# Value products of two mixers as plain float32 in column halves, a sixteenth pair slot for expert weights, and the last normed tile scaled on GpSimd

**Profiler page.** The page is one execution under the profiler, slowest core; times in us unless marked ns, Lnnn a source line. Parts: engine busy times, 40 slices in busy tenths (PEclk is TensorE's granted clock), DMA queues, the critical chain, the costliest instruction groups (busy, mean ns, idle before and its releaser), DMA issues.

```text
span 2144.8 us, 26954 instructions
## 1 busy us (share of the span) xinstructions
PE 1879.2 (88%) x10524; PEld 1502.3 (70%) x10524; DVE 1014.5 (47%) x1990; ACT 782.6 (36%) x1447; POOL 381.0 (18%) x427
## 2 busy tenths in 40 slices
PE   6979969898798771699889999999899989999997
PEld 5868747677454440578778888787787778888785
DVE  4448666564230105487744433233687554433234
ACT  3232246411243322456534323212666443332211
POOL 0024035300122214024101211000124001110001
PEclk9989979998799996799899999999999899999998
DMA  4333300255899993111033333232211033333231
GB/s 144 88 101 89 118 1 2 79 194 214 322 387 395 397 384 135 39 50 60 21 98 109 98 98 99 81 97 88 69 60 50 20 98 118 99 98 99 89 99 49
DMA packets 134887, 264.46 MB, mean 123 GB/s; under 512 B 11616, under 2 KB 92128, under 8 KB 122464
## 3 DMA queue, kind: packets, MB, share of 16 engines
q1 hardware_dynamic: 116320, 228.35, 31.0%
q10 hardware_dynamic: 13312, 25.90, 3.5%
q0 software_dynamic: 5120, 8.40, 1.2%
HBM read 254.22 MB, written 16.78 MB: 126 GB/s over the span
## 4 chain that ended last, share of the span: by engine, by line
PE 53%; DMA 8%; DVE 7%; ACT 4%; issue 2%; POOL 1%; PEld 1%; PEldq 0%; ACTq 0%; POOLq 0%; DVEq 0%; SPq 0%
PE b L500 15%; PE b L501 14%; PE b L502 14%; DMA m<-in_w_gate_up 6%; PE b L1940 3%; ACT m L613 2%; DMA m<-in_w_down 1%; PE b L2465 1%; PE b L1965 1%; PE b L2451 1%; DVE m L2661 1%; PE b L2485 1%; PE b L2486 1%; DVE m L486 1%; PE b L2487 1%
## 5 line engine op out<-in xcount | busy, mean ns | idle before, releaser
L500 PE MATMUL b<-m,m 128*128 128x512 f32 (+3 forms) x2060 | 787.8, 382 | 80.4 <-DVE m L486 32.2
L501 PE MATMUL b<-m,m 128*128 128x512 f32 (+3 forms) x2060 | 779.0, 378 | 0.0
L502 PE MATMUL b<-m,m 128*128 128x512 f32 (+3 forms) x2060 | 777.7, 378 | 0.0
L486 DVE TENSOR_TENSOR m<-m,m 128x1024 fp32r<-128x1024 f32 (+1 forms) x212 | 279.7, 1326 | 520.9 <-ACT m L476 520.7
L500 PEld LDWEIGHTS b<-m,m 128*128 128x128 f32 x2060 | 396.7, 193 | 155.1 <-issue 33.6
L502 PEld LDWEIGHTS b<-m,m 128*128 128x128 f32 x2060 | 396.7, 193 | 68.7
L501 PEld LDWEIGHTS b<-m,m 128*128 128x128 f32 x2060 | 397.5, 193 | 65.5
L476 ACT ACTIVATE m<-m 128x1024 fp32r<-128x1024 f32 (+1 forms) x236 | 245.7, 1048 | 534.9 <-PE b L502 489.6
L1940 PE MATMUL b<-m,m 128*64 128x256 f32 x1024 | 126.4, 390 | 29.2 <-DMA m<-in_w_gate_up 27.5
L2910 POOL TENSOR_TENSOR m<-m,m 128x512 fp32r<-128x512 f32 x44 | 71.1, 1637 | 422.1 <-ACT m L2856 422.1
L1940 PEld LDWEIGHTS b<-m,m 128*64 128x64 f32 x1024 | 73.6, 139 | 80.6 <-issue 39.8
(11 more groups left out here) (338 smaller groups left out, 2082.4 us busy)
## 6 DMA issues: line engine op xcount, KB each, us to landing
m<-in_w_gate_up SPq DMA_DIRECT2D x64, 1024.0 KB
m<-in_w_gu SPq DMA_DIRECT2D x88, 512.0 KB, 3.5
m<-in_w_down SPq DMA_DIRECT2D x32, 1024.0 KB
m<-in_w_in SPq DMA_DIRECT2D x48, 512.0 KB, 4.2
m<-in_w_down SPq DMA_DIRECT2D x44, 512.0 KB, 3.7
m<-in_w_in SPq DMA_DIRECT2D x20, 448.0 KB, 3.5
m<-in_w_o SPq DMA_DIRECT2D x16, 512.0 KB, 3.8
s_gt<-m ACTq DMA_DIRECT2D x16, 256.0 KB, 2.2
```

What stands on the lines that cost most here:

```text
L486: e.tensor_tensor(flat(wlo[HX[i]], i), flat(raw[RX[i][0]], i), fr(flat(whi[HX[i]], i)), ALU.subtract).then_inc(sem("w_lo"), 1)
L500: e.matmul(out, xh, yh, start=start, stop=False, skip_group_check=True)
L501: e.matmul(out, xh, yl, start=False, stop=False, skip_group_check=True)
L502: return e.matmul(out, xl, yh, start=False, stop=stop, skip_group_check=True)
```

**Timings so far.**

| | before |
|---|---|
| median of 3 runs | 2139.77 us (2138.37 to 2140.61) |
| the profiled execution | 2146.05 us, span 2144.8 us |
| TensorE busy / VectorE / ScalarE / GpSimd | 88% / 47% / 36% / 18% |
| chain that ended last, by engine | PE 53%, DMA 8%, DVE 7%, ACT 4% |
| experts, 590 to 800 us: memory traffic | 387, 395, 397, 384 GB/s (slices of 53.6 us) |
| mixers | about 930 to 1100 us and 1540 to 1700 us |

**Computes.**

```python
def diff_attention(q, k, v, lam, lam_init, subln_g):      # 8 heads, 64 wide, two 32-wide maps each
    def block(args):                                       # 128 queries
        qi, start = args
        s = jnp.einsum('bqhcd,bkhcd->bhcqk', qi, k).astype(jnp.float32) * scale
        ...
        p = jax.nn.softmax(s, axis=-1)
        a = p[:, :, 0] - lam * p[:, :, 1]
        o = jnp.einsum('bhqk,bkhd->bqhd', a.astype(v.dtype), v).astype(jnp.float32)
        ...
def first_block(...):
    ...
    h = rmsnorm(x, norm_ffn[l])
    x = x + hier_moe(h, w_group[l], b_group[l], w_expert[l], b_expert[l], w_gate_up[l], w_down[l])
    return rmsnorm(x, norm_final)
def hier_moe(...):        # a token's two experts of 32; each: (silu(gate) * up) @ w_down
    ...
```

**Patch.** V is kept as one plain float32 tile, evicted by ScalarE alone. Of the two turned heads of a step, ScalarE evicts the first and VectorE the second, each once; there are four tiles for them instead of two, so an eviction waits for the value product two before. The value product is one float32 matmul for each head and block of keys, the two heads into the lower and the upper 64 partitions of the bank. The zero fills of V go. A sixteenth pair slot, cells 30 and 31, stands fourth in the order, where the three gain rows of the final norms lay before; these are now loaded behind the last expert's weights, by ScalarE. The scaling of the last tile of normed rows moves from the middle of the router's chain on VectorE to GpSimd.

```diff
-PAIRS = [(4, 5), (6, 7), (8, 9), (10, 11), (12, 13), ...]
+PAIRS = [(4, 5), (6, 7), (8, 9), (30, 31), (10, 11), (12, 13), ...]
...
-        VV = (M.r(4, 4, 192), M.r(4, 4, 192))
+        VV = M.f(4, 8, 64)
+        M.f(4096)
         PT0 = M.pos
-        PT2 = [(M.r(4, 256), M.r(4, 256)) for _ in range(2)]
+        PT2 = [M.f(4, 256) for _ in range(4)]
...
                 elif before is not None:
                     e.wait_ge(*at("w_lo", halved_by(before)))
-                elif cells[0] >= RING:
+                elif RING <= cells[0] < GAINS:
                     e.wait_ge(*at("w_used", CH["up0"]))
-                elif cells[0] >= GATED:
+                elif GATED <= cells[0] < RING:
                     e.wait_ge(*at("mg_v", 40))
                 elif cells[0] >= TAIL:
                     e.wait_ge(*at("w_used", CH["wout"]))
...
         def scalar_route(e):
...
-            e.dma_start(gF, io["norm_final"].partition_broadcast(P)).then_inc(sem("gF"), 16)
-            e.dma_start(gL, io["ln_in_g_2"].partition_broadcast(P)).then_inc(sem("gL"), 16)
-            e.dma_start(bL, io["ln_in_b_2"].partition_broadcast(P)).then_inc(sem("gL"), 16)
         def vector_route(e):
...
             c.inc(e.tensor_tensor(r3(10, 4), gl, bc(gx, 4), ALU.subtract))
-            normed(e, 3)
             for k, x in enumerate((oh1, oh2)):
...
             for t in range(NT):                    # GpSimd, router
                 rms_root(e, 1, t, st2)
+            normed(e, 3)
...
         def scalar_experts(e):
...
+            e.wait_ge(*at("w_used", CH["mix0"]))
+            e.dma_start(gF, io["norm_final"].partition_broadcast(P)).then_inc(sem("gF"), 16)
+            e.dma_start(gL, io["ln_in_g_2"].partition_broadcast(P)).then_inc(sem("gL"), 16)
+            e.dma_start(bL, io["ln_in_b_2"].partition_broadcast(P)).then_inc(sem("gL"), 16)
             meet(e)
...
         def scalar_job(e, l, j):
             if kind == "V":
-                for tt in range(2):
-                    m = e.activation(v_dst(0, j, tt), v_src(o, tt), ACT.Copy)
+                m = e.activation(VV[:, 2 * (n % 2):2 * (n % 2) + 2, 4 * (n // 2):4 * (n // 2) + 4, :],
+                                 o[:, :].rearrange("p (t h d) -> p t h d", t=2, h=4), ACT.Copy)
         def vector_job(e, l, j):
-            if kind == "V":
-                for tt in range(2):
-                    m = e.tensor_tensor(v_dst(1, j, tt), v_src(o, tt), fr(v_dst(0, j, tt)), ALU.subtract)
...
         def tensor_values(e, l, m_):
-            e.wait_ge(*at("m_l", 2 * (NST * l + 2 * m_ + 2)))
+            e.wait_ge(*at("m_h", NST * l + 2 * m_ + 2))
+            e.wait_ge(*at("m_l", NST * l + 2 * m_ + 2))
...
-            for hh in range(2):
-                ph, pl = PT2[hh]
-                sl = slice(64 * hh, 64 * hh + 128)
-                for kt in range(NT):
-                    vh, vl = VV[0][:, kt, p, sl], VV[1][:, kt, p, sl]
-                    e.matmul(o, vh, ph[:, kt, :], start=hh == 0 and kt == 0, stop=False, skip_group_check=True)
-                    e.matmul(o, vl, ph[:, kt, :], start=False, stop=False, skip_group_check=True)
-                    m = e.matmul(o, vh, pl[:, kt, :], start=False, stop=hh == 1 and kt == 3, skip_group_check=True)
+            for kt in range(NT):
+                for hh in range(2):
+                    m = e.matmul(o[64 * hh:64 * hh + 64, :], VV[:, kt, 2 * p + hh, :], PT2[2 * hh + m_ % 2][:, kt, :], start=kt == 0, stop=kt == 3, skip_group_check=True)
             m.then_inc(sem("m_pv"), 1)
...
+        def turned(k, hh):
+            return PT2[2 * hh + k // 2 % 2][:, :, P * (k % 2):P * (k % 2) + P], bank[4 + hh][:, :].rearrange("p (k n) -> p k n", n=P)
+        def turned_free(e, l, k):
+            if k >= 4:
+                e.wait_ge(*at("m_pv", 8 * l + k // 2 - 1))
         def scalar_turn_p(e, l, k):
-            n = NST * l + k
-            for hh in range(2):
-                e.wait_ge(*at("m_t", 2 * n + hh + 1))
-                if k >= 2:
-                    e.wait_ge(*at("m_pv", 8 * l + k // 2))
-                e.activation(PT2[hh][0][:, :, P * (k % 2):P * (k % 2) + P], bank[4 + hh][:, :].rearrange("p (k n) -> p k n", n=P), ACT.Copy).then_inc(sem("m_h"), 1)
+            e.wait_ge(*at("m_t", 2 * (NST * l + k) + 1))
+            turned_free(e, l, k)
+            e.activation(*turned(k, 0), ACT.Copy).then_inc(sem("m_h"), 1)
         def vector_turn_p(e, l, k):
-            n = NST * l + k
-            for hh in range(2):
-                ph, pl = [x[:, :, P * (k % 2):P * (k % 2) + P] for x in PT2[hh]]
-                e.wait_ge(*at("m_h", 2 * n + hh + 1))
-                e.tensor_tensor(pl, bank[4 + hh][:, :].rearrange("p (k n) -> p k n", n=P), fr(ph), ALU.subtract).then_inc(sem("m_l"), 1)
+            e.wait_ge(*at("m_t", 2 * (NST * l + k) + 2))
+            turned_free(e, l, k)
+            e.tensor_copy(*turned(k, 1)).then_inc(sem("m_l"), 1)
         def vector_mixer(e, l):
-            for x in VV:
-                for t in range(NT):
-                    e.tensor_copy(x[:, t, :, 64:128], zeros.rearrange("p (a b) -> p a b", a=4)).then_inc(sem("vz"), 1)
```

More of the change, by code:

```diff
@@ L138 @@
 SINGLES = [(0,), (1,), (2,), (3,)]
-TAIL, GATED, RING, MERGED = 4, 10, 16, 22
-PAIRS = [(4, 5), (6, 7), (8, 9), (10, 11), (12, 13), (14, 15), (0, 1), (2, 3), (16, 17), (18, 19), (20, 21), (22, 23), (24, 25), (26, 27), (28, 29)]
+TAIL, GATED, RING, MERGED, GAINS = 4, 10, 16, 22, 30
+PAIRS = [(4, 5), (6, 7), (8, 9), (30, 31), (10, 11), (12, 13), (14, 15), (0, 1), (2, 3), (16, 17), (18, 19), (20, 21), (22, 23), (24, 25), (26, 27), (28, 29)]
 def raw_places(n, first, end):
@@ L226, in build_program @@
         HX, HB = halves_places(len(chunks), (CH["gu0"], CH["mix1"], CH["gu1"]), WHOLE)
-        ATT = {"at_s": 96, "at_m": 96, "at_x": 96, "at_r": 48, "at_t": 96, "at_h": 48, "at_l": 48}
-        for cell, a, m in ((20, "at_s", "m_s"), (22, "at_m", "m_m"), (24, "at_x", "m_x"), (26, "at_r", "m_r"), (18, "at_t", "m_t"), (16, "at_h", "m_h"), (28, "at_l", "m_l")):
+        ATT = {"at_s": 96, "at_m": 96, "at_x": 96, "at_r": 48, "at_t": 96, "at_h": 48, "at_l": 48, "at_p": 96}
+        for cell, a, m in ((20, "at_s", "m_s"), (22, "at_m", "m_m"), (24, "at_x", "m_x"), (26, "at_r", "m_r"), (18, "at_t", "m_t"), (16, "at_h", "m_h"), (28, "at_l", "m_l"), (30, "at_p", "tr_v")):
             goes_on[f"w_raw{cell}"] = (a, ATT[a])
@@ L362, in build_program @@
         raw2 += [M.f(2, 1024) for _ in range(3)] + late2[0:3]
-        top = OW0 + 6144
+        gains = M.f(2, 1024)
+        assert M.pos <= M.size
         M.pos = ring0
-        raw2 += [M.f(2, 1024) for _ in range(3)] + late2[3:7]
+        raw2 += [M.f(2, 1024) for _ in range(3)] + late2[3:7] + [gains]
         assert M.pos <= FX
@@ L368, in build_program @@
         M.pos = M.size - 3072
-        assert top <= M.pos, (top, M.pos)
         gF, gL, bL = M.f(1024), M.f(1024), M.f(1024)
@@ L1604, in normed @@
             e.wait_ge(*at("tr_pe", 8 + 2 * t + 2))
-            e.tensor_scalar(XN2[t], XN2[t], st2[:, t:t + 1], None, ALU.mult).then_inc(sem("n2_xn"), 1)
+            e.tensor_scalar(XN2[t], XN2[t], st2[:, t:t + 1], None, ALU.mult).then_inc(sem("n2_xn" if t < 3 else "n2_x3"), 1)
         def store_normed(e, t):
-            e.wait_ge(*at("n2_xn", t + 1))
+            e.wait_ge(*(at("n2_xn", t + 1) if t < 3 else at("n2_x3", 1)))
             e.dma_start(H2[t * P:t * P + P, :], XN2[t]).then_inc(normed_stored(t)[0], 16)
@@ L2271, in build_program @@
         by_act = {j: sum(k[0] in "VQKUCD" for k in order[:n + 1]) for n, j in enumerate(order)}
-        by_dve = {j: sum(k[0] in "VQKCDMBY" for k in order[:n + 1]) for n, j in enumerate(order)}
+        by_dve = {j: sum(k[0] in "QKCDMBY" for k in order[:n + 1]) for n, j in enumerate(order)}
         NJ, NJA, NJD = [x[order[-1]] for x in (by_mm, by_act, by_dve)]
@@ L2289, in job_left @@
         def job_left(e, l, j):
-            if j[0] == "U":
+            if j[0] in "UV":
                 e.wait_ge(*at("jb_hi", NJA * l + by_act[j]))
@@ L2394, in vector_job @@
             o = bank[jbank[j]]
-            if kind == "U":
+            if kind in "UV":
                 return
-            if kind in "VQKCD":
+            if kind in "QKCD":
                 e.wait_ge(*at("jb_hi", NJA * l + by_act[j]))
@@ L2400, in vector_job @@
                 job_done(e, l, j)
-            if kind == "V":
-                for tt in range(2):
-                    m = e.tensor_tensor(v_dst(1, j, tt), v_src(o, tt), fr(v_dst(0, j, tt)), ALU.subtract)
-            elif kind == "Q":
+            if kind == "Q":
                 m = e.scalar_tensor_tensor(out=QT[1][:, n, :], in0=o[:, :], scalar=qsc[:, n:n + 1], in1=fr(QT[0][:, n, :]), op0=ALU.mult, op1=ALU.subtract)
@@ L2428, in sums @@
             return sm2[:, 2, 16 * p:16 * p + 16].rearrange("p (t h c) -> p t h c", t=4, h=2)[:, :, :, 0]
[L2430 to L2435, removed]
         def tensor_scores(e, l, s):
@@ L2460, in tensor_turn_p @@
```

(5 more changed lines are left out.)

**Predicted.** The prediction took TensorE to bound the mixers and the weight stream the experts. Its terms, 11 + 2.6 + 2.5 = 16 us, gave 2123.5 us, between 2115 and 2132.

**After the run.** Run time went down by 1.4%.

The kernel takes 2112.06 us (2110.65 to 2113.16) where the kernel before took 2140.19 us on the same chip: a ratio of 0.9856, 95% interval 0.9837 to 0.9876.

The account below looks back on a forecast made before the run.

Parts of the forecast that it names:

- they lie beside the path: Mixers: ScalarE and VectorE lose one eviction per step, VectorE also V's low parts; off TensorE's path, so given no time.
- The value products: Mixers: a block falls from 2.9 to 2.05 us, saving 0.8, over sixteen blocks 13 us, of which 11 count.
- That the halves overlap: Mixers' value products: paired half-output matmuls run together; otherwise a block takes about 4.1 us, kernel 2154 us; slower given 0.07.
- The experts' side: Experts and router: 2.6 us from one more pair slot plus 2.5 us from the earlier store and moved gain rows.
- The sixteenth slot: Experts, bound by the weight stream: a slot filled ahead takes 1 MB from the stream behind their start, 2.6 us.
- The earlier store: Router's chain: last normed tile scaled on GpSimd is stored earlier, without 1.5 MB of gain rows beside it; together 2.5 us.
- should cost little: Behind the last expert: gain rows load beside the scatter and the reload, at little cost; no size given.

**Why the prediction was right in its direction and fell short in its size.**

The prediction was 2123.5 us, between 2115 and 2132, as a sum of 11 us in the mixers and 5.1 us at the experts; measured were 2112.06 us, a ratio of 0.9856 (0.9837 to 0.9876), which is 31 us of 2140 by the ratio and 28 by the medians.

**The main cause.** The gain is in the two mixers, and more than half of it comes from the evictions that ScalarE and VectorE lost, not from the value products. With the old evictions of the turned maps put back, and with them their two tiles and TensorE's wait for the low halves, the kernel took 0.9937 of the time before (0.9917 to 0.9956) instead of 0.9856: some 17 us of the gain were lost. With the old products put back instead, it took 0.9913 (0.9897 to 0.9930): some 12 us were lost. These two intervals overlap, so which is the larger rests on the steps of the mixers. The first 15 steps of both mixers gained 24.0 us together. The old evictions took back 17.7 of them, and 13.8 with the low parts and zero fills of V put back too; the old products took back 7.8. Of the 17.7 and the 13.8 some 7.6 and 2.0 us are settling operations of VectorE that GpSimd delayed (below), so 10 to 12 us are left without them, an estimate from the durations of these operations.

**The step that failed: "they lie beside the path".** The prediction named VectorE's and ScalarE's lost evictions and gave them no time, since TensorE's waits were short from 930 to 1085 us. Two things were wrong with that reading. The mixer's first step begins at 909 us, so the window left out its first two steps, and with them TensorE's longest wait: 3.3 us until VectorE had the low part of V, at 928 us, behind which the granted clock was 0.50 for 3.2 us. And the mixer was taken as one stage with one limit, where it has three. In its first four steps VectorE was busy 36.7 of 38.1 us; it settles the rows of the last layer norm there, 2.45 us a step, beside the softmax and the evictions. In the last three it was busy 23.3 of 25.0 us. Only in the eight steps between was TensorE full, 74.8 of 76.9 us. The change took 5.9, 2.9 and 3.2 us from these three parts in mixer 1. The old evictions alone bring back 5.6 us in the first part, 2.2 in the last and nothing in the middle; the old products alone bring back 0.3, 0.8 and 3.2. That VectorE's own work was the limit of the first part is shown without the change: the kernel before, with 64 of 1024 columns settled and the rest left out, does these four steps in 32.4 us, as the changed kernel does, and ran at 0.9931 (0.9906 to 0.9955). For the last three steps it rests on VectorE's busy time and on the run with the old evictions; no run took other work from VectorE there.

**A collision inside that part.** VectorE's settling addition of 1024 columns takes 1.22 us, and 3.31 where GpSimd's subtraction for the weights had started just before it. The timeline of the kernel before:

```profile
924.29 2.34 POOL L2701 TENSOR_TENSOR m<-m,m 128x1024 fp32r<-128x1024 f32 x1 [5.53 <-PE b L2451]
924.41 3.31 DVE L634 TENSOR_TENSOR m<-m,m 128x1024 f32<-128x1024 f32 x1
...
927.64 0.74 DVE L2403 TENSOR_TENSOR m<-b,m 128x256 fp32r<-128x256 f32 x2
...
928.43 0.80 PE L500 MATMUL b<-m,m 128*128 128x512 f32 x1 [3.28 <-DVE m L2403]
```

The low part of V (the third line) comes right behind the delayed addition, and TensorE's wait of 3.3 us ends with it. The third step of mixer 2 after the change:

```profile
1541.77 2.35 POOL L2690 TENSOR_TENSOR m<-m,m 128x1024 fp32r<-128x1024 f32 x1 [4.36 <-PE b L2443]
1541.78 3.43 DVE L635 TENSOR_TENSOR m<-m,m 128x1024 f32<-128x1024 f32 x1
```

The addition ends 1.1 us after GpSimd's subtraction, as if it ran only then; where it started first (912.48 us after the change) it took 1.23 us, and the subtraction that began at 913.12 us was the longer one, 2.85 us. The Trainium skill has this on the page "SBUF — State Buffer", section "Who interferes with whom": a VectorE instruction with two inputs in SBUF and a GpSimd instruction that reads SBUF share a port, and the one that starts second is held until the first is done. The trace agrees: the addition took 2.1 and 2.2 us longer. Before the change each mixer had one such step (11.2 us for a step that took 7.9 after it); after it mixer 1 had none and mixer 2 had one (10.7 instead of 8.5 us). The second step is no accident: with 1024 columns settled it had the delay in all six mixers traced with the old evictions and in none of eight with the new ones. The third step is: in each of the four kernels with the new evictions one of the two mixers had the delay there, once the first mixer and three times the second. With the old evictions put back both had it there, and one of them a third time in its fourth step. So about 2 us for each of these is a matter of which of two engines comes first.

**The value products: right in the sum, for a wrong reason.** The forecast took 2.05 us for the new block of eight matmuls and a saving of 0.8, in all 13 us, of which 11 would count. Measured: 1.88 us a block for 2.87, and with them put back some 12 us were lost. The size is luck, for the price came from eleven records of the experts in 2.82 us, taken for eleven matmuls. A float32 matmul leaves two records (1024 for the 512 matmuls of that line), and in that stretch the granted clock was 0.50, half speed (1.2 instead of 2.4 GHz), after TensorE had stood idle through the gather (the clock is the last figure but two):

```profile
557.50:560.30 2.80, 2.79 (x14) 1.66 (x16) 0.00 (x0) 1.25 (x1) 0.93 (x1) 0.50 0.15 40
```

Two records for one and half the clock cancelled. At full clock a pair of such matmuls in the two halves of the output takes 1.88 / 4 = 0.47 us.

**That the halves overlap**, each with weights and data of its own, was counted on and was right. In the changed kernel's trace the records of a block come in pairs, one for each half, that start 0.007 us apart, and the next pair follows 0.21 us later. One after the other they would have taken longer than the old block's 2.87 us: the first transformer block has plain float32 matmuls into all of the output's partitions with 512 columns, whose records start 0.43 us apart at full clock, which makes an estimate of 16 x 0.43 / 2 = 3.4 us.

**The experts' side** was put at 5.1 us, and its size stays open. The sixteenth slot was to give 2.6 us of it: the experts took 2.1 us less from their first matmul to their last. The earlier store was to give 2.5 us together with the gain rows' absence: the experts began 3.5 us earlier, at 554.0 us. The store was issued 7.4 us earlier but landed 1.0 us earlier, since it then took 14.28 us among the weight loads; the rest is the gather, 3.84 us for 6.32. **The gain rows "should cost little"** missed: loaded behind the last expert they stand before its scatter, and the time from that scatter's issue to the reload grew from 11.1 to 14.1 us. Loaded behind the reload instead, it was 11.4. Together that is 2.8 us where 5.1 were counted, but in this pair of traces alone: four other traces of kernels with the new experts' part began their experts at 546.9 to 551.4 us, two with the old part at 555.5 and 556.9, and the kernel with the mixers' change alone ran at 0.9871 (0.9842 to 0.9900), an interval that overlaps the whole change's.

**What to carry to other kernels.**

A stage of many steps is not one stage where its steps carry different side work: make the table of busy time for its first, middle and last steps before calling an engine the limit, and let the window begin where the stage does. An engine that is full for a few steps makes every operation that it loses there count, though its share of the whole is under a half. A load that is moved out of a busy stretch is free only if no small transfer that something waits for stands behind it in the place it goes to.
